# One pair of projection tiles by high and low parts, and a two-phase depthwise convolution

**Profile.** How to read it: one execution, slowest core, us unless ns; L and a number is a source line. 1 busy time by engine, 2 the same in 40 slices (tenths; PEclk the granted TensorE clock), 3 DMA queues, 4 the chain that set the end, 5 groups by cost and what they waited for, 6 DMA issues and landing times.

```text
span 2557.7 us, 42620 instructions
## 1 busy us (share of the span) xinstructions
PE 2480.1 (97%) x16184; PEld 2197.7 (86%) x16184; DVE 1718.7 (67%) x2298; ACT 1151.9 (45%) x1694; POOL 453.2 (18%) x353
## 2 busy tenths in 40 slices
PE   8999999999995899999999999999999999999996
PEld 7544455568774899999999999999999999999996
DVE  6899776567577666665565655756557566565776
ACT  5202645551234345444454444444454445444673
POOL 0000011100000014213032131321312214213141
PEclk9999999999997899999999999999999999999998
DMA  8100211048774468676686776866758668577995
GB/s 182 26 17 10 80 40 37 11 146 267 266 238 140 143 192 214 158 213 171 180 223 160 202 187 162 232 164 193 203 154 227 165 192 210 154 216 191 281 302 163
DMA packets 656234, 429.07 MB, mean 168 GB/s; under 512 B 30544, under 2 KB 632016, under 8 KB 655056
## 3 DMA queue, kind: packets, MB, share of 16 engines
q1 hardware_dynamic: 628000, 385.06, 52.1%
q0 software_dynamic: 27600, 41.31, 7.8%
q10 hardware_dynamic: 480, 0.39, 0.1%
HBM read 359.45 MB, written 67.24 MB: 167 GB/s over the span
## 4 chain that ended last, share of the span: by engine, by line
PE 84%; DVE 10%; DMA 2%; ACT 2%; issue 1%; POOL 1%; SPq 0%; POOLq 0%; DVEq 0%; ACTq 0%
PE ps L1594 41%; PE ps L1613 21%; PE ps L1321 8%; DVE rows L1737 6%; PE ps L1426 4%; PE ps L1411 3%; PE ps L1283 3%; PE ps L1308 2%; PE ps L1363 1%; DVE over_t L2050 1%; DMA fin_x<-resid 1%; PE ps L1264 1%; POOL resid L843 0%; DMA raw<-w_down 0%; PE ps L1445 0%
## 5 line engine op out<-in xcount | busy, mean ns | idle before, releaser
L1594 PE MATMUL ps<-x_h,w_l 128*128 128x288 f32 x2816 | 829.4, 295 | 0.0
L1594 PE MATMUL ps<-x_l,w_h 128*128 128x288 f32 x2816 | 828.0, 294 | 0.0
L1594 PE MATMUL ps<-x_h,w_h 128*128 128x288 f32 x2816 | 828.0, 294 | 0.0
L2089 DVE TENSOR_TENSOR w_l<-raw,w_h 128x1024 fp32r<-128x1024 f32 (+1 forms) x480 | 637.1, 1327 | 278.4 <-ACT w_h L1137 276.8
L1137 ACT ACTIVATE w_h<-raw 128x1024 fp32r<-128x1024 f32 (+1 forms) x480 | 545.2, 1143 | 453.4 <-PE ps L1613 261.7
L1594 PEld LDWEIGHTS ps<-x_l,w_h 128*128 128x128 f32 x2816 | 528.4, 188 | 0.0
L1594 PEld LDWEIGHTS ps<-x_h,w_l 128*128 128x128 f32 x2816 | 528.3, 188 | 0.0
L1594 PEld LDWEIGHTS ps<-x_h,w_h 128*128 128x128 f32 x2816 | 528.3, 188 | 0.0
L1613 PE MATMUL ps<-h_h,w_l 128*128 128x288 f32 x1408 | 415.4, 295 | 1.3 <-DVE h_l L2269 1.3
L1613 PE MATMUL ps<-h_l,w_h 128*128 128x288 f32 x1408 | 414.6, 294 | 0.0
L1613 PE MATMUL ps<-h_h,w_h 128*128 128x288 f32 x1408 | 414.5, 294 | 0.0
(11 more groups left out here) (294 smaller groups left out, 2482.5 us busy)
## 6 DMA issues: line engine op xcount, KB each, us to landing
raw<-w_gate SPq DMA_DIRECT2D x176, 512.0 KB, 4.4
raw<-w_up SPq DMA_DIRECT2D x176, 512.0 KB, 4.0
raw<-w_down SPq DMA_DIRECT2D x128, 704.0 KB, 5.8
e_x<-x SPq DMA_DIRECT2D x18, 512.0 KB, 4.7
resid<-e_x SPq DMA_DIRECT2D x18, 512.0 KB, 3.2
s_x<-resid SPq DMA_DIRECT2D x18, 512.0 KB, 3.4
resid<-s_r SPq DMA_DIRECT2D x18, 512.0 KB, 2.7
tokens<-s_h SPq DMA_DIRECT2D x18, 512.0 KB, 3.8
```

The lines of the kernel that those rows point to most:

```text
L1594: ins = e.matmul(ps[:, bank, 0:SLOTS], lhs(k), rhs[:, k, 0:SLOTS], start=m == 1, stop=m == 3 * KD)
L2089: e.tensor_tensor(w_l[:, m % SPLIT, 0:k * P], raw[:, m % RAW, 0:k * P], w_h[:, m % SPLIT, 0:k * P].bitcast(F32), ALU.subtract).then_inc(lo ...
```

**Old kernel.**

| | before |
|---|---|
| median of the runs, us | 2559.53 |
| the profiled execution, its own time / its span, us | 2559.56 / 2557.7 |
| TensorE products (PE) / weight loads (PEld), busy us | 2480.1 (97%) / 2197.7 (86%) |
| VectorE (DVE) busy us | 1718.7 (67%) |
| ScalarE (ACT) / GpSimd (POOL) busy us | 1151.9 (45%) / 453.2 (18%) |
| chain that ended last, by engine | PE 84%, DVE 10%, DMA 2%, ACT 2% |
| granted TensorE clock, mean | 0.987 |

**Task.**

```python
def encoder_trunk(x, ...):                 # DEPTH = 1; a sample of 2048 tokens, a prompt of 256; D = 1024
    h = rmsnorm(x, norm1_g[l])
    z = h @ w_in[l]                        # 1024 x 1792, float32
    u_pool, u_lru, u_gate, u_conv = z[..., :o1], z[..., o1:o2], z[..., o2:o3], z[..., o3:]
    y_pool = pool_mixer(u_pool, ...)
    ...                                    # y_lru: bidirectional recurrence on u_lru, gated by u_gate
    y_conv = conformer_conv(u_conv, ...)
    x = x + jnp.concatenate([y_pool, y_lru, y_conv], axis=-1) @ w_out[l]
    x = x + expert_choice_ffn(rmsnorm(x, norm2_g[l]), ...)   # 16 experts

def conformer_conv(u, dw_w, dw_b, gn_g, gn_b, pw_w, pw_b):
    a, g = jnp.split(u, 2, axis=-1)        # 256 channels each
    v = a * jax.nn.sigmoid(g)
    v = depthwise_conv(v, dw_w, dw_b, 15, 15)                # 31 taps over time
    v = jax.nn.silu(group_norm(v, gn_g, gn_b, 4))
    return v @ pw_w + pw_b
```

**Modification.** The tiles a1 and g1 are made by `pair_half`: the two weight tiles are loaded by themselves into spare rows and split into high (ScalarE) and low (VectorE) parts; the normalised tokens are split piece by piece (half of the 1024 inputs by 256 tokens), the high part by ScalarE, the low part by GpSimd, with four pieces in flight; TensorE adds three fp32r products for each of the 8 blocks of inputs, in the same banks of 256 tokens as the first pair, and ScalarE moves the results by `pair_evac`. The convolution is done on even and odd tokens apart: 16 even-numbered taps on one half of the tokens, 15 odd-numbered taps on the other half, and 16 sums of neighbouring taps on sums of neighbouring tokens, from which three further instructions make the even and the odd outputs. Each of these has half a row. The three of one step do not wait for each other; one wait follows each step. The second part of `mean_of(0)` moves from after segment 2 to after segment 3 of the tile G_P1.

```diff
+HALF = (HI - LO) // 2
...
+        at_row = lambda r: Region(rows_at + 4 * (ROW * r + PAD))
+        aw_h = at_row(2).take("aw_h", [P, 2, KD, P], F32R)
+        aw_in = at_row(4).take("aw_in", [P, 2, KD, P], F32)
+        aw_l = at_row(4).take("aw_l", [P, 2, KD, P], F32R)
+        pieces = [at_row(r).take(f"piece{r}", [P, 2, KD // 2, PAIR], F32R) for r in (7, 8, 10, 11)]
...
+        pair_part = lambda j: (N_SEG + j // 2, normT[:, KD // 2 * (j % 2):KD // 2 * (j % 2) + KD // 2,
+                                                     PAIR * (j // 2):PAIR * (j // 2) + PAIR])
...
+            for n in range(2):
+                for q in range(PARTS):
+                    e.dma_start(aw_in[BLK * q:BLK * q + BLK, n, :, :],
+                                w_in[QD * q:QD * q + QD, bass.ds(FIRST_W[2 + n] * P, P)].rearrange(
+                                    "(k i) n -> i k n", i=BLK)).then_inc(aw_ld, 16)
             bd_load(0)
-            for n in range(2, 8):
+            for n in range(4, 8):
...
+            for j in range(2 * N_SEG):
+                piece = pieces[j % len(pieces)]
+                e.wait_ge(pair_hi, 2 + j + 1)
+                e.tensor_tensor(piece[:, 1, :, :], pair_part(j)[1], piece[:, 0, :, :].bitcast(F32), ALU.subtract
+                                ).then_inc(pair_lo, 1)
...
+            def pair_high(j):
+                before = j - len(pieces)
+                if before >= 0 and before % 2:
+                    e.wait_ge(first_full, 2 * N_SEG + before + 1)
+                elif before >= 0:
+                    e.wait_ge(pair_used, before // 2 + 1)
+                e.activation(pieces[j % len(pieces)][:, 0, :, :], pair_part(j)[1], ACT.Copy).then_inc(pair_hi, 1)
+
+            e.wait_ge(aw_ld, BDP)
+            for n in range(2):
+                e.activation(aw_h[:, n, :, :], aw_in[:, n, :, :], ACT.Copy).then_inc(pair_hi, 1)
...
+            e.wait_ge(n1_tr, NT)
             for s in range(N_SEG - 2, N_SEG):
                 first_evac(0, s)
+                pair_high(2 * (s - N_SEG + 2))
                 first_evac(1, s, ACT.Sigmoid)
+                pair_high(2 * (s - N_SEG + 2) + 1)
...
-            evac(G_A1, 3, ACT.Identity)
-            e.wait_ge(glu, 1)
-            evac(G_G1, 1, ACT.Sigmoid)
+            def pair_evac(g, s, row, func):
+                t0, c0 = first_cols(s - N_SEG)
+                e.wait_ge(first_full, 2 * s + g + 1)
+                e.activation(rows[:, row, c0:c0 + PAIR], ps[:, first_bank(g, s), 0:PAIR], func).then_inc(first_out, 1)
+
+            for j in range(2 * N_SEG):
+                if j + len(pieces) < 2 * N_SEG:
+                    pair_high(j + len(pieces))
+                if j == 1:
+                    e.wait_ge(glu, 1)
+                if j % 2:
+                    pair_evac(0, pair_part(j)[0], 3, ACT.Identity)
+                    pair_evac(1, pair_part(j)[0], 1, ACT.Sigmoid)
+            e.sem_inc(seg_out, 2 * NS)
...
+            def pair_half(j):
+                s = pair_part(j)[0]
+                piece = pieces[j % len(pieces)]
+                if j == 0:
+                    e.wait_ge(aw_lo, 2)
+                e.wait_ge(pair_lo, j + 1)
+                for g in range(2):
+                    if j % 2 == 0:
+                        e.wait_ge(first_out, 2 * (s - 2) + g + 1)
+                    for m in range(KD // 2):
+                        k = KD // 2 * (j % 2) + m
+                        for weight, part in ((aw_l, 0), (aw_h, 0), (aw_h, 1)):
+                            ins = e.matmul(ps[:, first_bank(g, s), 0:PAIR], weight[:, g, k, :], piece[:, part, m, :],
+                                           start=k == 0 and weight is aw_l,
+                                           stop=k == KD - 1 and part == 1)
+                    if j % 2:
+                        ins.then_inc(first_full, 1)
+                    elif g:
+                        ins.then_inc(pair_used, 1)
+
+            for j in range(2 * N_SEG):
+                pair_half(j)
+            e.sem_inc(seg_full, 2 * NS)
             e.wait_ge(cst_ld, 32)
-            for n, g in ((2, G_A1), (3, G_G1), (4, G_P0)):
-                z_first(g, n)
+            z_first(G_P0, 4)
-            z_first(G_P1, 5, between=((2, lambda: mean_of(0, 3, 4)),))
+            z_first(G_P1, 5, between=((3, lambda: mean_of(0, 3, 4)),))
...
+            for n in range(2):
+                e.wait_ge(pair_hi, n + 1)
+                e.tensor_tensor(aw_l[:, n, :, :], aw_in[:, n, :, :], aw_h[:, n, :, :].bitcast(F32), ALU.subtract
+                                ).then_inc(aw_lo, 1)
...
-                tap = lambda k: vec[:, V_DW + 31 * i + k:V_DW + 31 * i + k + 1]
-                step.link(e.tensor_scalar(rows[:, c, mid], rows[:, v, LO - 15:HI - 15], tap(0),
-                                          vec[:, V_DWB + i:V_DWB + i + 1], ALU.mult, ALU.add))
-                for k in range(1, 31):
-                    ins = e.scalar_tensor_tensor(out=rows[:, c, mid], in0=rows[:, v, LO - 15 + k:HI - 15 + k],
-                                                 scalar=tap(k), in1=rows[:, c, mid],
-                                                 op0=ALU.mult, op1=ALU.add)
-                    if k < 30:
-                        step.link(ins)
-                    else:
-                        ins.then_inc(conv_done, 1)
-                        e.wait_ge(conv_done, i + 1)
-                    if i == 1 and k == 9:
+                taps = vec[:, V_DW + 31 * i:V_DW + 31 * i + 31]
+                bias = vec[:, V_DWB + i:V_DWB + i + 1]
+                x0 = lambda j, n: rows[:, v, LO - 13 + 2 * j:LO - 13 + 2 * (j + n) - 1:2]
+                x1 = lambda j, n: rows[:, v, LO - 14 + 2 * j:LO - 14 + 2 * (j + n) - 1:2]
+                even = rows[:, 6, 0:HALF + 1]
+                odd = rows[:, 6, HALF + 8:2 * HALF + 8]
+                both = rows[:, 9, 0:HALF + 15]
+                cross = rows[:, 9, HALF + 16:2 * HALF + 16]
+                pair = rows[:, 9, 2 * HALF + 16:2 * HALF + 32]
+                twice = rows[:, 6, 2 * HALF + 16:2 * HALF + 17]
+                if i == 0:
+                    e.wait_ge(zeroed, 8)
+                step.done(e.tensor_tensor(pair[:, 0:15], taps[:, 0:30:2], taps[:, 1:31:2], ALU.add))
+                step.done(e.tensor_copy(pair[:, 15:16], taps[:, 30:31]))
+                step.done(e.tensor_scalar(twice, bias, 2.0, None, ALU.mult))
+                step.link(e.tensor_tensor(both, x0(0, HALF + 15), x1(0, HALF + 15), ALU.add))
+                for q in range(16):
+                    sources = [(even, x0(q - 1, HALF + 1), taps[:, 2 * q:2 * q + 1], bias)]
+                    if q < 15:
+                        sources.append((odd, x1(q, HALF), taps[:, 2 * q + 1:2 * q + 2], None))
+                    sources.append((cross, both[:, q:q + HALF], pair[:, q:q + 1], twice))
+                    for out, src, weight, first in sources:
+                        if q:
+                            ins = e.scalar_tensor_tensor(out=out, in0=src, scalar=weight, in1=out,
+                                                         op0=ALU.mult, op1=ALU.add)
+                        elif first is None:
+                            ins = e.tensor_scalar(out, src, weight, None, ALU.mult)
+                        else:
+                            ins = e.tensor_scalar(out, src, weight, first, ALU.mult, ALU.add)
+                        step.done(ins)
+                    step.wait()
+                    if i == 1 and q == 4:
                         centre(0, 0, 1, 2)
-                    if i == 1 and k == 20:
+                    if i == 1 and q == 10:
                         centre(0, 3, 4)
+                if i == 0:
+                    e.wait_ge(first_full, 4 * N_SEG)
+                step.done(e.tensor_tensor(rows[:, c, LO:HI:2], even[:, 0:HALF], odd, ALU.add))
+                step.link(e.tensor_tensor(cross, cross, odd, ALU.subtract))
+                e.tensor_tensor(rows[:, c, LO + 1:HI:2], cross, even[:, 1:HALF + 1], ALU.subtract
+                                ).then_inc(conv_done, 1)
+                e.wait_ge(conv_done, i + 1)
```

More of the change, by code:

```diff
@@ L438, in encoder_layer @@
         thp_ge, thp_cnt = sem_of("thp_ge"), sem_of("thp_cnt")
-        th_cand, CAND0 = thp_ge, DIGITS
-        th_sum, SUM0 = sm_exp, len(BATCH)
+        pair_lo, PL0 = thp_ge, 2 * N_SEG
+        aw_lo, UL0 = u_lo, 2
+        pair_used, PU0 = thp_cnt, N_SEG
+        pair_hi, PH0 = sm_exp, 2 + 2 * N_SEG
+        aw_ld, BDP = bdp_ld, 80 + 2 * 16 * PARTS
+        th_cand, CAND0 = thp_ge, PL0 + DIGITS
+        th_sum, SUM0 = sm_exp, PH0 + len(BATCH)
         rk_in, rk_out = sem_of("rk_in"), sem_of("rk_out")
@@ L539, in w_load @@
             def w_load(n, c):
-                if n in (2, 3):
-                    e.wait_ge(first_full, 2 * N_SEG - 3 + n)
-                elif n > 3:
+                if n in (4, 5):
+                    e.wait_ge(first_full, 2 * N_SEG - 5 + n)
+                elif n > 5:
```

(20 more changed lines are left out.)

**Forecast.** VectorE and TensorE were taken as tied from about 85 to 257 us, with TensorE becoming the limit; 10 - 1 + 1 gave about 10 us earlier, so 2550 us, range 2544.5 to 2556.5.

**Effect.** New time over old: 1.0062, so slower.

The changed kernel took 2573.53 us (median of four runs, 2572.32 to 2575.3), the kernel before, beside it, 2558.88 us: a ratio of 1.0062 with a 95% interval of 1.005 to 1.0074. The profiled execution took 2573.95 us, its span is 2572.1 us.

The account below looks back on a forecast made before the run.

Parts of the forecast that it names:

- GpSimd's low part of 1024 elements takes about 2.3 us ..., so it keeps up: In the pair of tiles: GpSimd makes each low part in under the 2.9 us TensorE uses a piece; first piece perhaps 1 us.
- 23 us less for both convolutions: VectorE: half-row operations make each convolution about 70 us instead of about 82, ending near 235 us.
- 52 us for the pair: TensorE: 432 fp32r products of 256 tokens at about 120 ns replace plain float32 tiles of 61.84 us, saving 10.
- TensorE thus becomes the limit: From about 85 to 257 us: of VectorE's 23 us gain only the 1.1 us of TensorE's waiting is seen.
- Everything after moves along with it: After the second half's means: later stages are TensorE's own, so they shift by the same about 10 us earlier.
- The sum of 10 us: Whole kernel: 10 saved on the pair, minus 1 for the first piece, plus 1 of waiting, about 10 us earlier.
- strided reads at half rate: VectorE's convolutions: 31 strided half operations each cost 1.2 us more, VectorE ends some 50 us later, about 2610 us; slower: 0.06.

**Why the prediction was wrong: GpSimd's price was read where VectorE stood still.**

The change makes two projection tiles by three fp32r products, for which GpSimd makes the low parts of the tokens, and halves the convolution's instructions on VectorE. The forecast was 2550 us, 10 us faster; it became 2573.5 us, against 2558.9 before.

**The main cause of the measured outcome.** While GpSimd subtracts, VectorE stands for about 2 us per subtraction. The first convolution, from the product by the gate to the last sum, took 107.2 us in the changed kernel (85.8 to 193.0 us); with the 18 subtractions left out, the third product of each block reading the high part of the tokens in their place and all else kept, it took 71.5 us (86.2 to 157.7). The difference of 35.7 us is 17 operations of VectorE held up by some 2.1 us each; the first subtraction came before the convolution and held up another. With the subtractions left out the kernel took 2544.6 us, 29 us less than with them and 14 us less than before, so they turned a gain into a loss. Adding 18 such subtractions to the kernel before, with nothing of the change, cost 24 us (2582.3 us).

**The step that failed** was "GpSimd's low part of 1024 elements takes about 2.3 us ..., so it keeps up". The price came from a row of 5155 ns for 2320 elements on GpSimd, and the trace of before shows what VectorE did there (timelines from 318 us):

```profile
321.90 5.20 POOL L795 TENSOR_TENSOR rows<-rows 128x2320 f32<-128x2320 f32 x1 [19.38 <-ACT rows L1051]
327.66 5.11 POOL L795 TENSOR_TENSOR rows<-rows 128x2320 f32<-128x2320 f32 x1 [0.57 <-ACT rows L1051]
```

```profile
333.42 2.58 DVE L1858 SCALAR_TENSOR_TENSOR rows<-rows 128x2320 f32<-128x2320 f32 x1 [23.33 <-ACT rows L1064]
```

GpSimd worked from 321.9 to 332.8 us, and VectorE's next instruction came at 333.4 us after 23.3 us of idle time. In the new place VectorE runs without a break. The price itself was right for a subtraction that goes first (the first took 2.38 us); the time that the two engines wait for each other was put at nothing, and so the mean became 3.36 us. The prediction also asked only whether GpSimd would feed TensorE in time, and not what it would do to VectorE, which was tied with TensorE for the end of this stretch. What happens is a taking of turns: beside half-row operations (1.42 us alone) both engines had a period of some 3.5 us, beside full-row taps (2.64 us alone) one of some 4.65 us.

The wait does not depend on how much VectorE has to read: in the kernel before with the added subtractions a VectorE operation on 8 elements with two inputs, 0.17 us by itself, took 1.76 us. The Trainium skill, "SBUF — State Buffer", section "Who interferes with whom", states the rule: a VectorE instruction with two inputs in SBUF contends with a GpSimd instruction that reads SBUF, through an exclusive lock and not by sharing bandwidth. This trace agrees, since an operation that reads 8 elements would lose little by sharing bandwidth. Operations with one input were held up as well: one on 8 elements took 1.87 us there, where the like one just before it took 0.17, and the first of the 47 half-row operations of the changed kernel (one input, times a weight, plus a bias) took 2.85 us, and 0.89 with the subtractions left out. ScalarE made its high parts in 1.06 us with GpSimd's work and without it. The same section of the Trainium skill says "PE and ACT never wait on anyone"; this case agrees for these parts of ScalarE (ACT).

**The sum, term by term.**
- VectorE, "23 us less for both convolutions": right in itself. Alone, the new convolution let VectorE end at 231.1 us in place of 257.1. In the whole change the first convolution lost 35.7 us to GpSimd, and VectorE ended at 267.2 us, 10 us later than before.
- TensorE, "52 us for the pair": right in itself, 50.3 us without GpSimd's work. With it the pair lasted 59.2 us (85.95 to 145.18), so of the 10 us expected 2.6 were left. Of the 8.9 us more, 5.3 us are waits for the pieces, which the step on GpSimd had ruled out; the rest was not broken down.
- "TensorE thus becomes the limit": wrong in consequence. With GpSimd's work VectorE became the limit, and the loss is more than its own 10 us: TensorE reached the first means at 176 us, stood 16.8 us until the first convolution was done, and went on to the tiles behind them in its program, which needed nothing of it, only at 197.9 us. It came to the second means at 271.75 us, 4.5 us after VectorE was done. With these means put later in TensorE's program the wait was gone, but the second means still began only at 267.65 us, and the kernel took 2570.9 us: the place of the means costs 2 to 3 us of the 15, VectorE's lateness the others.
- "Everything after moves along with it": right. The second means moved by 14.6 us, the time by 14.65.
- The sum of 10 us: with GpSimd's subtractions left out the second means came 13.9 us earlier than before and the time fell by 13.9 us, so the other terms hold and were a little too small.

**The rival that was named**, strided reads at half rate, did not come. In the new convolution alone, operations that read every second element took 1.42 to 1.43 us, those on contiguous elements 1.42.

**What to carry to other kernels.**

In these runs the price of a subtraction on GpSimd was its own time and, where VectorE was at work on rows in SBUF at the same moment, with one input or with two, nearly the same time taken from VectorE. Look in the trace at what VectorE was doing beside the row that gives the price. Work of this kind that is moved to an "idle" GpSimd is free only in stretches where VectorE is idle or far from the critical path. Where two engines are tied, shortening one shows nothing (the convolution alone: 2556.7 against 2558.5 us), and a delay to either shows in full, or more where an engine waits for it ahead of independent work that stands behind in its program.

**What the runs showed of the hardware that was not expected.**

The time that one GpSimd subtraction of 1024 elements takes from VectorE was not the same in two kernels. With two different inputs and an fp32r output a full-row tap took 4.63 us in place of 2.65, some 2.0 more (the kernel with the convolution of before); with the same float32 input twice and a float32 output it took 4.16 us, some 1.5 more (the kernel before with the subtractions added). It follows the subtraction's own time, read from one that went first: 2.38 us with two inputs, 1.88 us with the same input twice, so VectorE lost some 0.4 us less than that in both. Which of the differences makes the subtraction shorter was not examined. The first of the 18 in the kernel before with the subtractions added, in its timeline from 78 us:

```profile
78.18 1.88 POOL L788 TENSOR_TENSOR rows<-normT 128x1024 f32<-128x1024 f32 x1
```

The stop of TensorE cost more than its length. Windows of the changed kernel (bounds and length in us; busy us and count of PE, PEld, DVE, ACT, POOL; granted clock, DMA share, GB/s):

```profile
176.00:185.00 9.00, 0.26 (x2) 0.00 (x0) 8.93 (x8) 0.38 (x1) 0.00 (x0) 0.72 0.22 58
185.00:193.00 8.00, 0.00 (x0) 0.00 (x0) 7.89 (x6) 0.00 (x0) 0.00 (x0) 0.50 0.00 0
193.00:198.00 5.00, 4.95 (x7) 2.23 (x8) 4.90 (x6) 0.00 (x0) 0.00 (x0) 0.59 0.00 0
198.00:226.00 28.00, 28.00 (x66) 12.35 (x65) 27.79 (x24) 2.39 (x4) 0.00 (x0) 1.00 0.00 0
```

TensorE stands from 176.2 us on. In the second half of the wait the granted clock is 0.50, the lower of its two levels (1.2 GHz), and for most of the 5 us behind it too: the six records of the first means took 4.83 us, where they took 2.58 us without the wait. After that the clock is full again. So the stop of 16.8 us cost TensorE some 19 us.
